# Attention scores in pairs of kv groups on 64 rows of TensorE each, with one exponential per bank

### What does this kernel compute?

```python
# attention: 16 query heads, 4 kv groups of 4 heads, head dim 64; a chunk of 64 queries reads 3 chunks of 64 keys
s = jnp.einsum('bnqkgd,bnskd->bnkgqs', q, k) * (HEAD_DIM ** -0.5)
s = s - alibi_slopes()[:, :, None, None] * dist[None, None]      # slope of head h: 2^(-(h+1)/2)
s = jnp.where(valid, s, NEG_INF)
e = jnp.exp(s - m)
probs = e / (jnp.sum(e, axis=-1, keepdims=True) + jnp.exp(sink - m))
o = jnp.einsum('bnkgqs,bnskd->bnqkgd', probs, v)
# gated MLP mixer: u, v of 3072 columns, 8 groups, chunks of 128 tokens
z = jax.nn.gelu(h @ w_uv); u, v = z[..., :3072], rms_norm(z[..., 3072:], v_g)
y = (u * (einsum('gij,bnjgc->bnigc', tril(w_s), vb) + b_s)) @ w_out
# feed-forward of each layer
h = h + jnp.square(jax.nn.relu(n @ ffn_w1)) @ ffn_w2
```

### Which lines change?

Prompt scores are computed for two kv groups at once (`sd`, in place of two `sc`). One group's matmuls use rows 0 to 63, the other's rows 64 to 127, in two banks, and the keys are no longer padded with zeros. The bias comes by four matmuls of 128 columns and 64 rows for each bank, the scores by two of 256 columns and 64 rows. A bank now holds heads h and h+2 of a group, whose slopes differ by a factor of two; that factor goes into the query scale and the bias, so that one exponential of 512 columns takes the place of two of 256. The query projections run in the order 0, 2, 1, 3, and the merging of attention with projections is dealt by the bundles' costs. The distance between `uu` and its `sp` begins at 7 and shrinks toward the end of the mixer to the number of token groups (2 or 3).

```diff
+QORDER = [0, 2, 1, 3, 4, 6, 5, 7]
...
 def attn_bundles(st, tiles):
-    units = [(t, g) for t in tiles for g in range(4)]
+
+    pairs = [(t, p) for t in tiles for p in range(2)]
     out = []
-    for i in range(len(units) + 4):
-        if i < len(units):
-            for half in range(2):
-                out.append(([("sc", st) + units[i] + (half,)], 1024))
-        if 2 <= i < len(units) + 2:
-            out.append(([("pv", st) + units[i - 2]], 1024))
-        if i >= 4 and units[i - 4][1] == 3:
-            out.append(([("tr", st, units[i - 4][0])], 1024))
+    for i in range(len(pairs) + 2):
+        for half in range(2):
+            if i < len(pairs):
+                out.append(([("sd", st) + pairs[i] + (half,)], 2048))
+            if 1 <= i <= len(pairs):
+                t, p = pairs[i - 1]
+                out.append(([("pv", st, t, 2 * p + half)], 1024))
+        if i >= 2 and pairs[i - 2][1] == 1:
+            out.append(([("tr", st, pairs[i - 2][0])], 1024))
     return out
+
+
+def banks_of(s):
+
+    _, st, t, p, half = s
+    return [("sc", st, t, 2 * p + i, half) for i in range(2)]
...
+def behind(st, n):
+
+    ng = len(groups_of(st))
+    return max(7 - max(0, n // ng - 13), ng)
+
+
 def gmlp_steps(st):
     grp = groups_of(st)
     ng = len(grp)
     out = v_steps(st)
     queue = []
+    n = 0
     for g in range(8):
         for j in range(3):
             for gi in range(ng):
+                n += 1
                 out.append(("uu", st, g, j, gi))
                 if (g, j, gi) == (0, 0, 1):
 
                     out.append(("rv", st, 0))
                 queue.append(("sp", st, g, j, gi))
-                if len(queue) > 6:
+                while len(queue) > behind(st, n):
...
-    cut = next(i for i, (steps, _) in enumerate(attn) if steps[0] == ("sc", st, 4, 0, 0))
-    drain = 6 + next(i for i, (steps, _) in enumerate(attn) if steps[0] == ("tr", st, 0 if st == 0 else 3))
+    cut = next(i for i, (steps, _) in enumerate(attn) if steps[0] == ("sd", st, 4, 0, 0))
+    drain = 4 + next(i for i, (steps, _) in enumerate(attn) if steps[0] == ("tr", st, 0 if st == 0 else 3))
     if st == 0:
         halo = [(slot, 1600) for slot in pooled_norm(0, "nh", "h")] + qkv_bundles(0, "h", 128, halo=True)
-        out[tail:tail] = flat(attn[:4])
-        out += flat(attn[4:7])
+        out[tail:tail] = flat(attn[:2])
+        out += flat(attn[2:4])
+        cut += 4
+        part = later[:4] + halo + later[4:]
+        out += flat(merged((attn[4:cut], cost_of(attn[4:cut])), (part, 1.05 * cost_of(part))))
+        out += flat(attn[cut:drain])
+    else:
         cut += 5
-        out += flat(merged((attn[7:cut], 58000), (rest + later[:4] + halo + later[4:], 84000)))
-    else:
-        cut += 10
-        out += flat(attn[:7])
-        out += flat(merged((attn[7:cut], 58000), (later[:10] + rest + later[10:] + qkv_bundles(st, 2, 128), 74000)))
-    out += flat(attn[cut:drain])
+        part = later[:10] + rest + later[10:]
+        out += flat(attn[:1])
+        out += flat(merged((attn[1:cut], cost_of(attn[1:cut])), (part, 1.1 * cost_of(part))))
+        out += flat(alongside(attn[cut:drain], qkv_bundles(st, 2, 128)))
...
-            take(s, [4, 5] if s[2] < 5 else [4, 5, 2])
-            PU[s] = (pu // 2 % 4, pu % 2)
-            PUREL[s] = holder.get(PU[s])
-            holder[PU[s]] = ("pv",) + s[1:4]
-            pu += 1
+        elif k == "sd":
+            for sc in banks_of(s):
+                take(sc, [4, 5] if s[2] < 5 else [4, 5, 2])
+                PU[sc] = (pu // 2 % 4, pu % 2)
+                PUREL[sc] = holder.get(PU[sc])
+                holder[PU[sc]] = ("pv",) + sc[1:4]
+                pu += 1
...
-    kz1 = carve(18432, [4, TMAX - 512], BF16)
+    kz1 = carve(18432, [2, TP - 512], BF16)
+    ksm = carve(20480, [4, 128], BF16)
...
-            elif k == "sc":
-                _, _, t, g, half = s
+            elif k == "sd":
+                _, _, t, p, half = s
                 if first("bias"):
                     pe.wait_ge(bl, 16)
                 if first(("kv", st)):
-                    pe.wait_ge(kvi, 4 + 3 * st)
+                    pe.wait_ge(kvi, 2 + 3 * st)
                 if t == 0 and st == 1 and first("halo"):
                     pe.wait_ge(halos, 2)
-                pbi = 2 if (st == 0 and t == 0) else 0
-                out, done = bank(s)
-                pe.matmul(out[:], identb[:], bias4[:, pbi:pbi + 2, :].rearrange("p a b -> p (a b)").unsqueeze(1).to_broadcast([128, 2, 256]), start=True, stop=False)
+                c = 4 * p + half
+                outs2 = [bank(sc) for sc in banks_of(s)]
                 for hl in range(2):
-                    c = (g // 2) * 4 + 2 * half + hl
-                    evicted(head_job("qp", st, gi_of(st, t), c))
-                    for kt in range(2):
-                        if t - 1 + kt >= 0 or st == 0:
-                            evicted(kjob(st, t - 1 + kt, g))
-                        o = hl * 256 + kt * 128
-                        ins = pe.matmul(out[:, o:o + 128], kv_of(st, t - 1 + kt, g)[0], qview(st, c, t * 128, 128), start=False, stop=(hl == 1 and kt == 1))
-                ins.then_inc(done, 1)
+                    evicted(head_job("qp", st, gi_of(st, t), c + 2 * hl))
+                for kt in range(2):
+                    row = 4 if st == 0 and t == 0 and kt == 0 else 2 * kt
+                    if t - 1 + kt >= 0 or st == 0:
+                        evicted(kjob(st, t - 1 + kt, 2 * p))
+                    for qb in range(2):
+                        for i, (out, done) in enumerate(outs2):
+                            lo = 64 * i
+                            o = out[:].rearrange("p (h k q) -> p h k q", h=2, k=2)[:, :, kt, 64 * qb:64 * qb + 64]
+                            pe.matmul(o, bias4[lo:lo + 64, row + qb, :], bias4[lo:lo + 64, 10, :].rearrange("p (h q) -> p h q", h=2), start=(kt == 0 and qb == 0), stop=False)
+                    for i, (out, done) in enumerate(outs2):
+                        lo = 64 * i
+                        o = out[:].rearrange("p (h k q) -> p h k q", h=2, k=2)[:, :, kt, :]
+                        ins = pe.matmul(o, kv_of(st, t - 1 + kt, 2 * p)[0][lo:lo + 64, :], qview(st, slice(c, c + 3, 2), t * 128, 128)[lo:lo + 64], start=False, stop=(kt == 1))
+                        if kt:
+                            ins.then_inc(done, 1)
             elif k == "pv":
                 _, _, t, g = s
                 out, done = bank(s)
@@ -1183,11 +1214,11 @@
                     if t - 1 + kt >= 0 or st == 0:
                         evicted(vjob(st, t - 1 + kt))
                 for hh in range(4):
-                    sc = ("sc", st, t, g, hh // 2)
+                    sc = ("sc", st, t, g, hh % 2)
                     evicted(sc)
                     slot, half = PU[sc]
                     for kt in range(2):
-                        o = (hh % 2) * 256 + kt * 128
+                        o = (hh // 2) * 256 + kt * 128
...
-            elif k in ("sc", "ss"):
+            elif k == "sd":
+                for sc in banks_of(s):
+                    b, use = BANK[sc]
+                    slot, half = PU[sc]
+                    if PUREL[sc] is not None:
+                        pvb, _ = BANK[PUREL[sc]]
+                        act.wait_ge(full[pvb], FULL[PUREL[sc]])
+                    act.wait_ge(full[b], FULL[sc])
+                    act.activation(Pu[slot][:, half, :], pb[b][:], AF.Exp, scale=float(SLOPES[4 * sc[3] + sc[4]])).then_inc(ev[b], 1)
+            elif k == "ss":
...
+                    if gi != 2:
+                        o = khal[:, p, :] if gi == "h" else kview(t0 // 128, p, n)
+                        ins = dve.scalar_tensor_tensor(o, x, cnt[:, CN_QK + 1:CN_QK + 2], ri, ALU.mult, ALU.mult)
+                        continue
                     for half in range(2):
                         lo, hi = 64 * half, 64 * half + 64
-                        g = 2 * p + half
-                        o = khal[lo:hi, g, :] if gi == "h" else kview(t0 // 128, g, n)[lo:hi, :]
+                        o = ksm[lo:hi, 2 * p + half, :]
...
+    rows = [np.tile(a[:, 64 * i:64 * i + 64].T, (2, 1)) for a in (prev, own, prev0) for i in range(2)]
+    unit = np.tile(np.eye(64), (2, 1))
+    unit = np.concatenate([unit, 0.5 * unit], 1)
+    cbias = np.stack(rows + [s_own, 0.5 * s_own, s_cache, 0.5 * s_cache, unit], axis=1).astype(np.float32)
     trilT = (np.arange(128)[:, None] <= np.arange(128)[None, :]).astype(np.float32)
     p = np.arange(128)[:, None]
     c = np.arange(8)[None, :]
-    h = 4 * (2 * (c // 4) + p // 64) + c % 4
+    h = 4 * (2 * (c // 4) + p // 64) + c % 2
```

More of the change, by code:

```diff
@@ L141, in qkv_bundles @@
     lag = 2 if gi == 0 else 1
-    heads = [("qp", st, gi, c) for c in range(8)]
+    heads = [("qp", st, gi, c) for c in QORDER]
     if gi == 0:
@@ L268, in early_steps @@
     k = [("kp", 1, 0, p) for p in range(2)]
-    q = [("qp", 1, 0, c) for c in range(8)]
```

(44 more changed lines are left out.)

### What does the profiler show before the change?

How to read it: one execution, slowest core, us unless ns; L and a number is a source line. 1 busy time by engine, 2 the same in 40 slices (tenths; PEclk the granted TensorE clock), 3 DMA queues, 4 the chain that set the end, 5 groups by cost and what they waited for, 6 DMA issues and landing times.

```text
span 1975.3 us, 34880 instructions; the slowest of 8 cores (1970.8 to 1975.3 us)
## 1 busy us (share of the span) xinstructions
PE 1922.0 (97%) x11757; PEld 993.8 (50%) x11757; DVE 868.3 (44%) x1738; ACT 747.9 (38%) x1523; POOL 298.6 (15%) x354
## 2 busy tenths in 40 slices
PE   6899999999999999999999999999999999999998
PEld 2554444446554444444565455555555545555554
DVE  2555422385662144324755442237656621343236
ACT  4774421363332333233585432116543323332113
POOL 3111102230001200331111200124000012000210
PEclk9999999999999999999999999999999999999999
DMA  8726564244433534544872355223653333433212
GB/s 193 122 41 117 96 118 72 52 76 80 81 65 70 107 67 84 116 98 102 203 125 56 70 109 106 54 38 59 116 111 59 56 70 65 86 75 76 54 22 97
DMA packets 42739, 170.98 MB, mean 87 GB/s; under 512 B 6584, under 2 KB 11192, under 8 KB 31032
## 3 DMA queue, kind: packets, MB, share of 16 engines
q0 software_dynamic: 23936, 137.44, 39.3%
q1 hardware_dynamic: 18632, 31.32, 5.3%
HBM read 295.16 MB, written 11.80 MB: 155 GB/s over the span
## 4 chain that ended last, share of the span: by engine, by line
PE 91%; DVE 3%; issue 2%; ACT 2%; DMA 1%; DVEq 0%; ACTq 0%; POOL 0%; SPq 0%; POOLq 0%
PE pb L1257 24%; PE pb L1268 23%; PE pb L1337 9%; PE pb L1315 9%; PE pb L1307 7%; PE pb L1293 5%; PE pb L1142 4%; PE pb L1247 3%; PE pb L1177 1%; PE pb L1169 1%; PE pb L1279 1%; PE pb L1326 1%; DVE nT L1570 1%; PE pb L1191 1%; PE pb L1157 1%
## 5 line engine op out<-in xcount | busy, mean ns | idle before, releaser
L1257 PE MATMUL pb<-nT,wr 128*128 128x512 bf16 (+1 forms) x2560 | 480.3, 347 | 0.0
L1268 PE MATMUL pb<-arena,wr 128*128 128x512 bf16 (+1 forms) x2560 | 473.5, 347 | 0.0
L1268 PEld LDWEIGHTS pb<-arena,wr 128*128 128x128 bf16 x2560 | 229.1, 98 | 241.5
L1257 PEld LDWEIGHTS pb<-nT,wr 128*128 128x128 bf16 x2560 | 228.1, 98 | 236.4 <-issue 0.5
L1656 DVE TENSOR_TENSOR arena<-ad 128x512 bf16<-128x512 f32 x320 | 199.5, 640 | 293.2 <-ACT ad L1494 293.1
L1494 ACT ACTIVATE ad<-pb 128x512 f32<-128x512 f32 x320 | 163.3, 531 | 279.9 <-PE pb L1257 278.1
L1665 DVE TENSOR_TENSOR tp<-pb,rstd 128x512 f32<-128x512 f32 (+1 forms) x80 | 48.9, 611 | 340.5 <-PE pb L1268 340.3
L1315 PE MATMUL pb<-nT,wr 128*128 128x512 bf16 (+1 forms) x960 | 191.9, 347 | 0.0
L1307 PE MATMUL pb<-wr,nT 128*128 128x384 bf16 x1088 | 179.2, 326 | 5.7 <-DVE nT L1570 2.3
L1337 PE MATMUL pb<-arena,wr 128*128 128x512 bf16 (+1 forms) x960 | 178.6, 349 | 2.5 <-DVE tp L1742 2.1
L1353 ACT ACTIVATE sq<-hT 128x512 bf16<-128x512 f32 (+1 forms) x178 | 100.8, 568 | 208.6 <-DVE hT L1667 189.1
(11 more groups left out here) (187 smaller groups left out, 1789.3 us busy)
## 6 DMA issues: line engine op xcount, KB each, us to landing
wr<-w POOLq DMA_DIRECT2D x72, 1024.0 KB, 9.1
wr<-w_v POOLq DMA_DIRECT2D x16, 768.0 KB, 8.8
wr<-w_u POOLq DMA_DIRECT2D x16, 768.0 KB, 7.4
wr<-w_x POOLq DMA_DIRECT2D x16, 768.0 KB, 7.3
yT<-hT SPq DMA_DIRECT2D x34, 256.0 KB, 2.3
hT<-xT SPq DMA_DIRECT2D x32, 256.0 KB, 6.3
wr<-w_g POOLq DMA_DIRECT2D x7, 1024.0 KB, 9.0
wr<-w_q POOLq DMA_DIRECT2D x4, 1024.0 KB, 16.3
```

The lines of the kernel that those rows point to most:

```text
L1257: ins = pe.matmul(out[:, 0:n], w[:, kc, f % 4 * 128:(f % 4 + 1) * 128], nT[:, kc, t0:t0 + n], start=(kc == 0), stop=(kc == 7))
L1268: ins = pe.matmul(out[:, 0:n], w[:, f, :], hidg[gi][:, f, :], start=(i == 0), stop=(i == 31))
```

### How fast was the old version?

| What | Value |
|---|---|
| Median of three runs | 1978.07 us (lowest 1977.25) |
| Profiled execution, its own time | 1976.7 us |
| Span of its slowest core | 1975.3 us (all cores 1970.8 to 1975.3) |
| PE busy | 1922.0 us, 97% |
| DVE, ACT, POOL busy | 868.3, 747.9, 298.6 us |
| Granted TensorE clock, mean of the core | 0.996 |

### What happened to the run time?

The edit cost 0.6% of the run time.

The changed kernel takes 1985.88 us (median) against 1978.41 us of the kernel before in the same comparison; the ratio is 1.006, with a 95% interval of 1.0042 to 1.0079. The forecast was 1960 us, 1946 to 1976. The two medians above differ by 0.4%; the ratio is higher because one of the changed kernel's six times is 2005.59 us.

A forecast was written before the change was run, and what follows sets the result against it. The prediction took TensorE to bound the kernel, busy 97% of the span at full clock. From 1978 us it took 27.5 for overlapping halves, added 10 for drains and took 2 for the distance: about 1959, predicted as 1960, range 1946 to 1976.

The forecast's parts named there:

- Row halves that run together save 27.5 us, drains take back 10: Score steps: overlapping halves take 0.43 us, not 0.86, saving 27.5 us over 64 steps; partly exposed matmul tails cost 10.
- The waits for exponentials stay about as they are: Attention: ScalarE gets lighter but two banks are taken at once, so the 5.8 us of waits stay about the same.
- The clock was taken as full: Whole kernel: TensorE is busy 97% of the span at full clock; no time was set aside for a lower clock.
- The shrinking distance was put at 2 us: Mixer's end: the shrinking distance gives back perhaps 2 us of the waits there.
- The rival that led to "slower", halves that do not overlap: Score steps: no overlap, drains added without saving, about 1999 us; slower by over 2% had chance 0.04.

### Why was the prediction wrong?

The main cause of the slower kernel is the new order of the second stage's attention. With the new order in both stages, and every matmul and exponential as before, the kernel went from 1976.75 to 1992.4 us, 15.6 us slower; TensorE's idle time on core 1 rose from 8.0 to 19.8 us in the second stage's attention and not at all in the first's (7.8 and 7.4). With the old order put back in the changed kernel it took 1971.22 us and its ratio to the kernel before was 0.9966, where the changed kernel's was 1.006. That is still 12 us above the forecast sum of 1959; with that rest go longer waits for exponentials and a lower clock.

- **The order of the steps had no term in the sum.** The prediction weighed matmul columns, drains and exponentials, and passed over the new dealing of projections. It moved the samples' projections out from between the scores of tile 4 to the end of the merged stretch, and the samples' attention further back. Scores then come right behind the query projections that they need, with nothing to fill VectorE's and ScalarE's time: TensorE waits 2.7 and 2.9 us for query evictions near 1030 us, and 1.9, 2.6 and 1.5 us between 1060 and 1100. With the old order of the second stage in its early part alone (up to the first output projection), the first two waits vanished and core 1 took 1973.7 us for 1985.1; with it in the late part alone, the other three vanished and it took 1975.1. Each of these runs put a whole part back; that it was the samples' steps is read from the waits and the order, not shown by a run of its own.
- **"Row halves that run together save 27.5 us, drains take back 10" was right in kind and near in size.** Four 64-row bias matmuls took 0.13 us where four on full rows took 0.22. A step cost about 0.64 us against 0.86, 14 us over 64 steps, where 17.5 was forecast; what a step takes beyond its columns is about 0.21 us (0.64 less 0.43), 13 us and not 10. The Trainium skill, "TensorEngine Tiling (Array Packing)", Key Properties, states both halves of this: row tiles run in parallel, and a change of tiling mode drains the array. The trace agrees on the first. Of the 0.21 us, 0.09 pass before the step's first matmul, where none did before; which part of the 0.21 us is a drain, the trace does not tell.
- **"The waits for exponentials stay about as they are" failed, and ate much of the gain.** They went from 5.8 us (5.7 on core 1) to 14.3, and stayed at 14.1 with the old order, while the new order on the old matmuls had 7.9. In the first five tiles a step takes both score banks, so the next cannot start before both exponentials of the last are through, and ScalarE then stands waiting for scores (10.2 us before, 27.2 after). That this lump is the cause, and not simply that shorter steps reach the same exponentials sooner, is argued and not shown. The exponentials' busy time fell from 79.3 to 69.4 us, and the waits grew all the same; no run had 64-row steps with the old exponentials.
- **The clock was taken as full.** On core 1, TensorE was busy for 36.3 us at 1.2 GHz instead of 3.4, a loss of 18.2 us for 1.7. In the kernel with the new order and old matmuls it fell to 0.50 right after a stretch in which TensorE was busy for 2.38 of 5 us, so waits are enough to bring it down. The Trainium skill, "TensorE: Matmul & The Clock Gate", HAM oscillation — how this bites in real kernels, describes such a fall: the clock drops behind gaps in TensorE's work, and the work after them starts at the lower clock. The trace agrees: eight matmuls took 3.58 us soon after a wait of 2.62 us and 1.89 us later. But the changed kernel with the old order still had 22.9 us at 1.2 GHz with 58.8 us idle, more than the new order on old matmuls (14.4 us with 65.4 idle). Some of it comes with the 64-row form in either order of attention: between 70 and 120 us all eight cores of both kernels with that form have such a stretch, and none of the two with the old matmuls (the new order of the query projections goes with the form in these runs). TensorE was emptier there too (on core 1 from 107 to 113 us it was busy for 2.45 to 3.38 us, against 4.80 to 4.85 with the old matmuls), so whether idle time alone does it or the 64-row matmuls themselves take part stays open; running the halves in turn left both idle time and clock nearly as they were and did not separate them.
- **The shrinking distance was put at 2 us and gave 5 to 7.** With the distance kept at six steps the changed kernel took 1992.47 us, 0.85% above the kernel before instead of 0.6%; 3.9 us show as idle time on core 1.
- **The rival that led to "slower", halves that do not overlap, was not what happened.** The time came out slower by a road that was not on the list.

Put together by ratios: the order adds about 0.7 to 0.9% (1.0074 on the old matmuls, 1.006 against 0.9966 on the new), the distance takes off about 0.25%, and the 64-row form with its single exponential brings nothing that shows (1.0085 with it and 1.0074 without, both in the new order at the old distance; the intervals, of about 0.2% either way, overlap). On core 1 with the old order, the changed kernel did 17.9 us less work at full speed than the kernel before, and lost 9.7 us more to the clock and 5.4 more to idle time, in which the waits for exponentials rose by 8.4.

### What carries over to other kernels?

In this kernel, with TensorE busy 97% of the time, the list that interleaves its work was worth as much as the matmuls saved (15.6 us against 14): price a change of order by walking each step back to what it needs and counting what stands between, and time order and form apart. When a step takes more buffers at once, ask who frees them: here two banks that alternated before came as one lump, and the waits for the engine behind them went from 5.8 to 14.3 us. And saved matmul time that turns into waits can be paid twice, since the clock falls after them.

### What did the runs show of the hardware?

I had not expected waits of which none in attention was longer than 2.9 us to bring the granted clock to 1.2 GHz in a kernel as dense as this one. The changed kernel's timeline shows the price:

```profile
1070.45 0.61 PE L1264 MATMUL pb<-identb,bbc 128*128 128x128 bf16 x8 [2.62 <-DVE arena L1656]
...
1071.98 3.58 PE L1288 MATMUL pb<-nT,wr 128*128 128x512 bf16 x8
...
1076.24 1.89 PE L1288 MATMUL pb<-nT,wr 128*128 128x512 bf16 x8
```

Eight matmuls of the same line and shape took 3.58 us soon after a wait of 2.62 us, and 1.89 us a little later. Nor had I expected that row halves listed one after the other still overlap in part: 0.68 us a step, against 0.55 when alternated. In that run's trace matmuls of the second half start ahead of matmuls of the first that stand before them in the program (at 99.25 and 99.34 us), so the order in which matmuls on different rows start was not that of the list.
